# Expert weights of a mixture-of-experts stage loaded with rows of one matrix spread over the partitions in another order

## The chip, the cores and the metric

The kernel runs on one core of one Trainium2 chip. The metric is the device time of one execution, in microseconds (us). "Before" was run three times; the median is 1492.98 us, the runs lie between 1491.32 and 1493.7 us. One further reading, the profile, records a single execution instruction by instruction.

## The reference

Two blocks of a neural network work one after the other on 256 tokens of 1024 numbers each, all in float32: first a Conformer/Mamba-2 block with a convolutional feed-forward part, then a block with two attentions and a two-level mixture of experts. Only the mixture is touched by the change:

```python
def hierarchical_moe(h, w_group, b_group, w_expert, b_expert, w_gate, w_up, w_down):
    t = h.reshape(B * S, D)                       # 256 x 1024
    g_prob = jax.nn.softmax((t @ w_group) + b_group)         # 4 groups, the best one is taken
    g_w, g_idx = lax.top_k(g_prob, 1)
    e_w, e_idx = lax.top_k(e_prob, EXPERT_TOPK)   # 2 of the group's 8 experts
    ...
    xs = t[tok]                                   # tokens sorted by expert
    hid = jax.nn.silu(lax.ragged_dot(xs, w_gate, sizes)) * lax.ragged_dot(xs, w_up, sizes)
    out = lax.ragged_dot(hid, w_down, sizes)
    y = jnp.zeros_like(t).at[tok].add(out * weights[order][:, None])
```

There are 32 experts. `w_gate` and `w_up` of one expert are 1024 x 512, `w_down` is 512 x 1024: three matrices of 2 MB (2.097 million bytes) each, 96 in all, 201 million bytes. The dimension that a matrix product sums over (1024 for gate and up, 512 for down) may be taken in any order, if both factors use the same one.

## The kernel before, in words

The program is written by hand: each engine has its own list of instructions, in a fixed order, and semaphores tie the lists together. Nothing is scheduled automatically. The stages run in the order of the reference. Up to the mixture, weights stream through two buffers (`dense`), loaded by the SyncE queue (SP), one matrix slice ahead of TensorE (PE).

The mixture works on pairs of experts, 16 pairs, up to 64 tokens for each expert. For one pair, PE does:

- `gather` (line 909): 48 small bfloat16 matmuls pick the pair's tokens out of `hpart` (three bfloat16 parts of the float32 activations) by a 0/1 matrix `sel`; the result, with the features on the partitions, goes to `xe` by ScalarE (ACT, line 1228).
- `gate_up` (line 927): 16 matmuls for gate and 16 for up with each of the two halves of PE's columns for one expert, 128x64 weights from `xe` against 128x512 of `gate_slot` and `up_slot`. That is 32 rows of the trace for gate and 32 for up. Gate also has to wait for `gate_in`, up for `up_in`, the arrivals of the loads.
- VectorE (DVE) multiplies silu(gate) by up (`hidden`, line 1768) into `hid`, with tokens on the partitions; `turn_hidden` (line 948) transposes `hid` in four blocks of 128 columns, ACT copies it to `hidT` (line 1240).
- `down` (line 927 too, both call the helper `both`): 32 matmuls with `hidT` and `down_slot`.
- `spread` (line 972): 16 matmuls bring the two experts' outputs back to the tokens, and DVE adds them to `yacc` (line 1761).

Two pairs form a turn of a loop. PE's order in a turn (`two_pairs`) is: gate and up of the even pair, `hid` transposed, gather of the odd pair, down of the even pair, gate and up of the odd pair, spread of the even pair, `hid` transposed, down of the odd pair, gather of the next even pair, spread of the odd pair.

SP loads the weights in one queue, in order (`refill`): gates of pair p+1 when the gates of p-1 have been used, ups of pair p when the ups of p-1 have been used, downs of pair p when the downs of p-1 have been used. Gates have two buffers (`gate_slot[0]` in `arena`, `gate_slot[1]` is the two `dense` buffers), ups and downs have one each; every buffer is a pair of 16 KB per partition. The gates and ups of pair 0 are loaded much earlier, ahead of the loads for the `qk` projection; the downs of pair 0 and the gates of pair 1 while the routing is computed.

How a matrix lies in its buffer is set at lines 339 to 341: partition p holds the rows 8p to 8p+7 of gate and up, and 4p to 4p+3 of down, which are one piece of 16 KB in memory. So the k-th matmul of gate sums over the rows k, 8+k, 16+k and so on. To match this, `read_h` (line 1210, ACT) writes the activations permuted into `hrest`, and `hidden` (line 1768, DVE) reads and writes with a stride of 4 elements.

Of the kernel before, what the change touches and what calls it, by code (L numbers as in the profile page):

```python
# [22 lines left out]
P = 128  # L23
F32 = mybir.dt.float32
I32 = mybir.dt.int32
ALU = mybir.AluOpType
ACT = mybir.ActivationFunctionType
AX_X = mybir.AxisListType.X
ds = bass.ds
# [4 lines left out]
KD = D // P  # L34
# [76 lines left out]
SLOT = 4096  # L111
# [10 lines left out]
def program(nc, x, params, consts, final_rows, w_in, w_conv_out, w_ssm_out, w_o, w_up, w_down, w_ada, w_in2, w_pm, w_pd, w_out2,  # L122
            w_route, w_gate_e, w_up_e, w_down_e, out):
    with ExitStack() as ctx:
# [3 lines left out]
        def sem(name):  # L128
            return ctx.enter_context(nc.semaphore(name))

        def v3(ap, b):
            return ap.rearrange("p (a b) -> p a b", b=b)
# [21 lines left out]
        gate_slot = [[expert[0], expert[1]], [dense[0][:], dense[1][:]]]  # L154
        up_slot, down_slot = [expert[2], expert[3]], [expert[4], expert[5]]
# [10 lines left out]
        def carve(base, n):  # L166
            at[0] += n
            return base[:, at[0] - n:at[0]]
# [48 lines left out]
        hrest = v3(sc2_t[:], D)  # L217
# [5 lines left out]
        sgate, hid, hidT = (carve(hT_t, DE) for _ in range(3))  # L223
        sel = v3(carve(hT_t, 2 * TT * CAP).bitcast(BF16), 2 * TT * CAP)
        out_t = v3(hT_t[:], D)
        o, w = CON["att_mask"][0], sum(CON[n][1] for n in ("att_mask", "cos", "sin"))
# [34 lines left out]
        bank = [ctx.enter_context(nc.psum_tensor(f"bank{b}", [P, 512], F32)) for b in range(8)]  # L261
# [4 lines left out]
        def sem_(name):  # L266
            if name not in sems:
                sems[name] = sem(name)
            return sems[name]
# [4 lines left out]
        gate_in = [[sem(f"gate_in{r}_{e}") for e in range(2)] for r in range(2)]  # L274
        up_in, down_in = ([sem(f"{n}_in{e}") for e in range(2)] for n in ("up", "down"))
# [57 lines left out]
        def rows(w):  # L333
            return w.rearrange("(k p) n -> p k n", p=P)

        wi, wco, wso, wo_, wdn = rows(w_in), rows(w_conv_out), rows(w_ssm_out), rows(w_o), rows(w_down)
        wada, wi2, wpm, wpd, wo2 = rows(w_ada), rows(w_in2), rows(w_pm), rows(w_pd), rows(w_out2)

        wge = w_gate_e.rearrange("e (p k) n -> p e (k n)", p=P)
        wue = w_up_e.rearrange("e (p k) n -> p e (k n)", p=P)  # L340
        wde = w_down_e.rearrange("e (p k) n -> p e (k n)", p=P)
        wup2 = w_up.rearrange("(k p) (h n) -> p k h n", p=P, h=2)
        wglu2 = w_in[:, 0:2 * D].rearrange("(k p) (h n) -> p k h n", p=P, h=2)

# [7 lines left out]
        def _(sp):  # L352
# [73 lines left out]
                if u < 2:  # L426
                    load_ada(10 + u)

            def load_expert(slot, arrival, w, e, pair):

                src = w[:, ds(pair * 2 + e, 1), :].rearrange("p e n -> p (e n)")
                sp.dma_start(slot, src).then_inc(arrival, 16)

            def load_gates(r, pair):
                for e in range(2):
                    load_expert(gate_slot[r][e], gate_in[r][e], wge, e, pair)

            def load_ups(pair):
                for e in range(2):
                    load_expert(up_slot[e], up_in[e], wue, e, pair)  # L440

            def load_downs(pair):
                for e in range(2):
                    load_expert(down_slot[e], down_in[e], wde, e, pair)

            load_gates(0, 0)
            load_ups(0)
            for u, c in enumerate((0, 512, 1536, 2048)):
                load("qk", u, flat, wi2[:, :, c:c + 512])
# [6 lines left out]

            wait_all_read(sp, "out2")
            load_downs(0)

            sp.wait_ge(tile_done, TILE["out2", 3] + 1)  # L460
            load_gates(1, 1)
            sp.wait_ge(sem_("masked"), 16)
            sp.dma_start(final_g, final_rows).then_inc(final_in, 16)

            def refill(r, pair, v, gates=True):


                if gates:
                    sp.wait_ge(sem_("gate_used"), v)
                    load_gates(r, pair + 1)  # L470
                sp.wait_ge(sem_("up_used"), v)
                load_ups(pair)
                sp.wait_ge(sem_("down_used"), v)
                load_downs(pair)
# [538 lines left out]
        def _(act):  # L1013
            f = nc.scalar.activation
            own = Own(act, act_step)
# [82 lines left out]
            for rnd, (name, u) in enumerate(ROUNDS):  # L1098
# [6 lines left out]
                for c in range(TT):  # L1105
                    n = 2 * rnd + c
# [96 lines left out]
            act.wait_ge(sem_("r2_ssq"), 1)  # L1203

            def read_h(c):

                dst = hrest[:, c, :].rearrange("p (m i) -> p m i", m=KD)
                for half in range(2):
                    act.wait_ge(sem_("htok_done"), 2 * half + c + 1)
                    own.do(f(dst[:, :, half * 64:(half + 1) * 64],  # L1210
                             bank[2 * c + half][:].rearrange("p (i m) -> p m i", m=KD), ACT.Copy))
                f(hpart[0][:, c, :], hrest[:, c, :], ACT.Copy).then_inc(sem_("part_ready"), 1)

            read_h(0)
            act.wait_ge(sem_("route_exp"), 1)
            f(r_exp, r_exp, ACT.Exp).then_inc(sem_("route_exped"), 1)
            read_h(1)
            act.wait_ge(sem_("route_exp"), 2)
            f(r_e2, r_e2, ACT.Exp).then_inc(sem_("route_exped"), 1)
# [62 lines left out]
        def _(dve):  # L1282
            V = nc.vector
            own = Own(dve, dve_step)
            do = own.do
            stt, ts, tt = V.scalar_tensor_tensor, V.tensor_scalar, V.tensor_tensor
# [64 lines left out]
            with dve.Fori(0, 3) as i:  # L1351
                own.turns(i, 28, 3)
                for t in range(4):
                    b = wait_tile(dve, "xbc", t, i)
                    for m in range(2):
                        j = i * 8 + (2 * t + m)
                        src = b[:, m * T:(m + 1) * T].unsqueeze(1)
# [23 lines left out]
            for t in range(8):  # L1381
                b = wait_tile(dve, "xtok", t)
                c, q = t // 4, t % 4
# [231 lines left out]
            for t in range(8):  # L1615
                b = wait_tile(dve, "swap", t)
                dst = qk[:, 2 * t:2 * t + 2, :]
# [14 lines left out]
            for a in range(16):  # L1632
                r = a % 2
# [130 lines left out]
            def hidden(v):  # L1764
                dve.wait_ge(sem_("gate_silu"), v + 1)
                dve.wait_ge(sem_("up_used"), v + 1)

                tt(hid.rearrange("p (k i) -> p i k", k=4), sgate.rearrange("p (i k) -> p i k", k=4),  # L1768
                   bank[3][:].rearrange("p (i k) -> p i k", k=4), ALU.mult).then_inc(sem_("hid_ready"), 1)

            def read_second_half(r, v):
                dve.wait_ge(sem_("down_used"), v + 1)
# [2 lines left out]
            def two_pairs(own, pair, v, more):  # L1775
                hidden(v)
                if more:
                    select(own, 0, pair + 2, v + 2)
                read_second_half(0, v)
                hidden(v + 1)  # L1780
                add_spread(v)
                if more:
                    select(own, 1, pair + 3, v + 3)
                read_second_half(1, v + 1)
                add_spread(v + 1)
# [112 lines left out]
```

## Time and profile before

| | us |
|---|---|
| median of three runs | 1492.98 |
| the profiled execution, its own time | 1493.7 |
| its span, first to last instruction | 1491.9 |
| PE busy | 1397.0 (94%) |
| DVE busy | 610.3 (41%) |
| ACT busy | 234.2 (16%) |

The mean granted clock of TensorE is 0.975 of full speed. The profile's page divides the span into 40 slices of 37.3 us. The mixture begins near 1003 us (slice 27) and ends near 1468 us (slice 39); the routing ahead of it and the prefetches belong to slices 26 and 18. In the slices rows each digit is a share in tenths; the GB/s row tells what the DMA engines moved. Engine rows: PE is the matmuls, PEld the weight loads beside them.

### The profile page before, as it was taken

To read this page: it belongs to the slowest core of one execution; us is meant where nothing else is said; L and a number is where in the kernel's file an instruction comes from. 1 tells how busy PE (TensorE), PEld (TensorE's weight loads), DVE (VectorE), ACT (ScalarE), POOL (GpSimd) and SP (SyncE) were. 2 spreads that over 40 slices of the span, in tenths; PEclk is the share of its full clock that TensorE was granted. 3 is DMA by queue.
4 is the path that set the end of the run, shared out by engine and by line. 5 is a ranking of instruction groups with operands and counts; after the bars stand their busy time and mean duration, and the time that the engine had idled before them with its cause. 6 is when DMAs were issued, how large, how long until landed. Compare 5 with 4: busy or idle time off the path is not lost.

```text
span 1491.9 us, 18688 instructions
## 1 busy us (share of the span) xinstructions
PE 1397.0 (94%) x7116; PEld 1005.1 (67%) x7116; DVE 610.3 (41%) x1254; ACT 234.2 (16%) x434; POOL 49.4 (3%) x59
## 2 busy tenths in 40 slices
PE   6999999999898999998899999959999999999994
PEld 5888888888787888887684778834443444444442
DVE  2653488984215777701303444261220321221212
ACT  2211132200102000001201331031111111111011
POOL 0001002000000000000000000020000000000000
PEclk9999999999999999999799999969999999999997
DMA  5453333343355888759234133259999999999970
GB/s 199 160 169 113 114 114 113 129 138 129 113 177 202 298 284 279 230 149 344 91 124 163 57 114 113 81 215 376 428 429 428 429 428 428 428 429 429 429 290 32
DMA packets 124109, 350.24 MB, mean 235 GB/s; under 512 B 5136, under 2 KB 66576, under 8 KB 111760
## 3 DMA queue, kind: packets, MB, share of 16 engines
q1 hardware_dynamic: 121824, 348.17, 61.2%
q10 hardware_dynamic: 2224, 1.23, 0.3%
q8 instruction: 42, 0.69, 0.2%
q14 instruction: 19, 0.16, 0.0%
HBM read 348.34 MB, written 1.05 MB: 234 GB/s over the span
## 4 chain that ended last, share of the span: by engine, by line
PE 86%; DMA 7%; DVE 5%; issue 1%; ACT 1%; SPq 0%; DVEq 0%; ACTq 0%
PE bank L581 42%; PE bank L927 18%; DMA arena<-in_w_up 6%; PE bank L772 5%; PE bank L972 4%; PE bank L852 3%; PE bank L909 2%; PE bank L796 2%; PE bank L616 2%; PE bank L678 1%; PE bank L811 1%; PE bank L610 1%; PE bank L750 1%; DVE stat L1308 1%; PE bank L715 1%
## 5 line engine op out<-in xcount | busy, mean ns | idle before, releaser
L581 PE MATMUL bank<-hT,dense 128*128 128x256 f32 x2112 | 466.5, 383 | 7.9 <-ACT hT L1033 7.9
L581 PEld LDWEIGHTS bank<-hT,dense 128*128 128x128 f32 x2112 | 403.4, 192 | 64.2 <-issue 9.2
L927 PE MATMUL bank<-arena,scratch 128*64 128x512 f32 x768 | 168.2, 594 | 5.3 <-DMA arena<-in_w_up 3.9
L581 PE MATMUL bank<-arena,dense 128*128 128x256 f32 x768 | 168.2, 382 | 3.9 <-ACT arena L1033 3.9
L581 PEld LDWEIGHTS bank<-arena,dense 128*128 128x128 f32 x768 | 147.0, 192 | 24.6 <-issue 4.3
L927 PEld LDWEIGHTS bank<-arena,scratch 128*64 128x64 f32 x768 | 57.1, 137 | 111.4 <-issue 111.3
L927 PE MATMUL bank<-arena,hT 128*64 128x512 f32 x512 | 113.4, 595 | 0.0
L1768 DVE TENSOR_TENSOR hT<-hT,bank 128x512 f32<-128x512 f32 x16 | 16.6, 1039 | 219.8 <-PE bank L927 219.8
L1400 DVE SCALAR_TENSOR_TENSOR arena<-arena,par 128x256 f32<-128x256 f32 x240 | 98.7, 489 | 0.0
L927 PEld LDWEIGHTS bank<-arena,hT 128*64 128x64 f32 x512 | 35.4, 137 | 66.1 <-issue 63.9
L772 PE MATMUL bank<-region,dense 128*128 128x256 f32 x352 | 76.7, 380 | 0.0
L772 PEld LDWEIGHTS bank<-region,dense 128*128 128x128 f32 x352 | 66.7, 190 | 8.9
L1530 DVE SCALAR_TENSOR_TENSOR scratch<-arena,small,scratch 128x512 f32<-128x512 f32 x84 | 67.9, 809 | 3.0
L972 PE MATMUL bank<-region 128*128 128x256 f32 x256 | 62.2, 391 | 0.8 <-DVE region L1773 0.8
L852 PE MATMUL bank<-hT,dense 128*128 128x256 f32 x256 | 61.2, 385 | 0.0
L972 PEld LDWEIGHTS bank<-region 128*128 128x128 f32 x256 | 44.7, 189 | 19.5 <-issue 6.5
L1761 DVE TENSOR_TENSOR scratch<-scratch,bank 128x512 f32<-128x512 f32 x64 | 44.0, 687 | 33.7 <-PE bank L972 33.7
L927 PE MATMUL bank<-dense,scratch 128*64 128x512 f32 x256 | 56.3, 592 | 0.0
L852 PEld LDWEIGHTS bank<-hT,dense 128*128 128x128 f32 x256 | 46.5, 190 | 10.2 <-issue 5.0
L909 PEld LDWEIGHTS bank<-hT,region 128*128 128x128 bf16 x768 | 45.9, 101 | 10.9 <-issue 10.8
L909 PE MATMUL bank<-hT,region 128*128 128x128 bf16 x768 | 48.0, 225 | 5.0 <-DVE hT L1750 5.0
L1773 DVE COPY region<-bank 128x512 f32<-128x512 f32 x16 | 11.1, 692 | 98.4 <-PE bank L927 98.4
(255 smaller groups left out, 1047.9 us busy)
## 6 DMA issues: line engine op xcount, KB each, us to landing
arena<-in_w_up SPq DMA_DIRECT2D x32, 2048.0 KB, 17.2
arena<-in_w_down SPq DMA_DIRECT2D x32, 2048.0 KB, 14.9
dense<-in_w_in SPq DMA_DIRECT2D x24, 2048.0 KB, 8.0
arena<-in_w_gate SPq DMA_DIRECT2D x16, 2048.0 KB, 12.8
dense<-in_w_gate SPq DMA_DIRECT2D x16, 2048.0 KB, 17.3
arena<-in_w_ada SPq DMA_DIRECT2D x12, 2048.0 KB, 8.2
dense<-in_w_ffn_up SPq DMA_DIRECT2D x22, 1024.0 KB, 7.9
dense<-in_w_ffn_down SPq DMA_DIRECT2D x8, 1408.0 KB, 7.1
```

Of the source, the lines that this page charges most:

```text
L581: last = mm(b[:, m, :], chunk(k, m), src[:, k, :], start=k == 0, stop=k == k_n - 1)
L616: last = mm(bank[7][:, 0:T], ones, scr2[:, k, :], start=k == 0, stop=k == KD - 1)
L772: last = mm(b[:, m, :], w[:, k, :], act_t[:, k, :], start=k == 0, stop=k == KF - 1)
L796: last = mm(b[:], hT[:, k, c * P:(c + 1) * P], w[:, k, :], start=k == 0, stop=k == KD - 1)
L852: last = mm(b[:, m, :], w[:, k, (a % 4) * P:(a % 4 + 1) * P], hT[:, k, :], start=k == 0, stop=k == KD - 1)
L909: last = mm(bank[m // 4][:, (m % 4) * 2 * CAP:(m % 4 + 1) * 2 * CAP], hpart[n][:, c, m * P:(m + 1) * P], sel[:, r, c * 2 * CAP:(c + 1) * 2 ...
L927: last = mm(dst[e * CAP:(e + 1) * CAP, :], tokens(k, e), w[e][:, k, :], start=k == 0, stop=k == k_n - 1)
L972: last = mm(b[:, m, :], oute[:, r, j * P:(j + 1) * P], selT[:, r, :], start=True, stop=True)
L1400: stt(conv_o[:, k, :], glu_v[:, k, ds(i, T)], par_at("conv_w", i + k * CK), conv_o[:, k, :], ALU.mult, ALU.add).then_inc(sem_("tap"), 1)
L1530: ins = stt(acc, w[:, k, :], cact[:, k:k + 1], acc, ALU.mult, ALU.add)
L1761: tt(yacc[:, 2 * q:2 * q + 2, :], yacc[:, 2 * q:2 * q + 2, :], v3(bank[6 + q % 2][:], T), ALU.add).then_inc(sem_("y_added"), 1)
L1768: tt(hid.rearrange("p (k i) -> p i k", k=4), sgate.rearrange("p (i k) -> p i k", k=4), bank[3][:].rearrange("p (i k) -> p i k", k=4), ALU. ...
```

## The change

Partition p of a buffer now holds the rows p, 128+p, 256+p and so on of the matrix: eight rows of 512 numbers for gate and up, four rows of 1024 numbers for down. The activations and `hid` keep their natural order for that, so the two strided accesses go.

```diff
-        wge = w_gate_e.rearrange("e (p k) n -> p e (k n)", p=P)
-        wue = w_up_e.rearrange("e (p k) n -> p e (k n)", p=P)
-        wde = w_down_e.rearrange("e (p k) n -> p e (k n)", p=P)
+        wge = w_gate_e.rearrange("e (k p) n -> p e k n", p=P)
+        wue = w_up_e.rearrange("e (k p) n -> p e k n", p=P)
+        wde = w_down_e.rearrange("e (k p) n -> p e k n", p=P)
...
-            def load_expert(slot, arrival, w, e, pair):
-                src = w[:, ds(pair * 2 + e, 1), :].rearrange("p e n -> p (e n)")
-                sp.dma_start(slot, src).then_inc(arrival, 16)
+            def load_expert(slot, arrival, w, k, e, pair):
+                src = w[:, ds(pair * 2 + e, 1), :, :].rearrange("p e k n -> p (e k) n")
+                sp.dma_start(v3(slot, SLOT // k), src).then_inc(arrival, 16)
...
             def read_h(c):
-                dst = hrest[:, c, :].rearrange("p (m i) -> p m i", m=KD)
                 for half in range(2):
                     act.wait_ge(sem_("htok_done"), 2 * half + c + 1)
-                    own.do(f(dst[:, :, half * 64:(half + 1) * 64],
-                             bank[2 * c + half][:].rearrange("p (i m) -> p m i", m=KD), ACT.Copy))
+                    own.do(f(hrest[:, c, half * 512:(half + 1) * 512], bank[2 * c + half][:], ACT.Copy))
...
             def hidden(v):
-                tt(hid.rearrange("p (k i) -> p i k", k=4), sgate.rearrange("p (i k) -> p i k", k=4),
-                   bank[3][:].rearrange("p (i k) -> p i k", k=4), ALU.mult).then_inc(sem_("hid_ready"), 1)
+                tt(hid, sgate, bank[3][:], ALU.mult).then_inc(sem_("hid_ready"), 1)
```

The calls pass k = 8 (`KD`) for gate and up and 4 for down. No instruction is added, removed or moved on any engine. On SP's queue, inside the loop over the pairs, there stands before (the name after the arrow is the matrix read, the numbers are partitions x elements of one transfer):

```order
L432 DMA arena<-in_w_down 128x4096 x2
L432 ISA
L432 DMA dense<-in_w_gate 128x4096
L432 ISA
L432 DMA dense<-in_w_gate 128x4096
L432 DMA arena<-in_w_up 128x4096 x2
```

and now, at the same place:

```order
L431 DMA arena<-in_w_down 128x4x1024 x2
L431 ISA
L431 DMA dense<-in_w_gate 128x8x512
L431 ISA
L431 DMA dense<-in_w_gate 128x8x512
L431 DMA arena<-in_w_up 128x8x512 x2
```

The same transfers of the same 2 MB are issued in the same order; a partition's 16 KB now come from four or eight places.

## Rows read from the trace of the kernel before

**Rows 1.** The page: PE busy, and GB/s moved in 40 slices

```profile
PE 1397.0 (94%) x7116; PEld 1005.1 (67%) x7116; DVE 610.3 (41%) x1254; ACT 234.2 (16%) x434; POOL 49.4 (3%) x59
GB/s 199 160 169 113 114 114 113 129 138 129 113 177 202 298 284 279 230 149 344 91 124 163 57 114 113 81 215 376 428 429 428 429 428 428 428 429 429 429 290 32
```

**Rows 2.** The page: packets, and DMA issues (count, KB each, median us to landing)

```profile
DMA packets 124109, 350.24 MB, mean 235 GB/s; under 512 B 5136, under 2 KB 66576, under 8 KB 111760
arena<-in_w_up SPq DMA_DIRECT2D x32, 2048.0 KB, 17.2
dense<-in_w_in SPq DMA_DIRECT2D x24, 2048.0 KB, 8.0
```

**Rows 3.** Chain of waits, 990 to 1492 us, in time order (start, us, what)

```profile
1060.42 13.91 PE bank L927 x64
...
1118.15 13.91 PE bank L927 x64
1132.74 18.25 DMA arena<-in_w_up
...
1191.36 18.43 DMA arena<-in_w_up
...
1367.67 18.36 DMA arena<-in_w_up
1386.16 7.09 PE bank L927 x32
...
1411.80 13.91 PE bank L927 x64
...
1456.09 7.04 PE bank L927 x32
```

**Rows 4.** Waits, 1000 to 1460 us (us in total, times, longest)

```profile
PE bank L927 <- DMA arena<-in_w_up: 3.9, 5, 0.9
```

**Rows 5.** SP's issues in order of time (start, us, engine, line)

```profile
1009.93 1.57 SPq L432 DMA_DIRECT2D arena<-in_w_gate  x2
```

**Rows 6.** Windows: start:end, length, PEclk, DMA share, GB/s

```profile
12.00:14.00 2.00, 1.00 1.09 375
38.00:40.00 2.00, 1.00 1.05 409
443.00:446.00 3.00, 1.00 1.09 356
448.00:456.00 8.00, 0.73 1.05 386
703.00:711.00 8.00, 0.71 1.05 387
888.00:892.00 4.00, 1.00 1.01 410
1100.00:1400.00 300.00, 1.00 1.01 429
```

**Rows 7.** The same with PE's busy time and count after the length

```profile
712.00:714.00 2.00, 1.95 (x5) 0.50 0.22 82
724.00:726.00 2.00, 2.00 (x6) 0.50 0.00 0
726.00:728.00 2.00, 2.00 (x6) 0.50 0.00 0
728.00:730.00 2.00, 2.00 (x11) 0.97 0.00 0
1386.00:1388.00 2.00, 1.84 (x10) 1.00 0.94 401
```

**Rows 8.** Timeline around 722 us (start, us, ..., idle before and its releaser)

```profile
722.60 42.68 PE L581 MATMUL bank<-hT,dense 128*128 128x256 f32 x184 [3.97 <-ACT hT L1033]
```

**Rows 9.** Groups by line, DVE, 1000 to 1470 us (busy, mean ns, idle)

```profile
L1768 DVE TENSOR_TENSOR hT<-hT,bank 128x512 f32<-128x512 f32 x16 | 16.6, 1039 | 219.8 <-PE bank L927 219.8
L1773 DVE COPY region<-bank 128x512 f32<-128x512 f32 x16 | 11.1, 692 | 98.4 <-PE bank L927 98.4
```

**Rows 10.** Groups by line, ACT, 960 to 1470 us

```profile
L1244 ACT ACTIVATE region<-bank 128x512 f32<-128x512 f32 x16 | 9.6, 597 | 100.7 <-PE bank L927 100.7
L1210 ACT ACTIVATE scratch<-bank 128x512 f32<-128x512 f32 x4 | 2.4, 592 | 1.0 <-PE bank L884 0.9
```

More of the change, by code:

```diff
@@ L427, in _ @@
                     load_ada(10 + u)
-            def load_expert(slot, arrival, w, e, pair):
-                src = w[:, ds(pair * 2 + e, 1), :].rearrange("p e n -> p (e n)")
-                sp.dma_start(slot, src).then_inc(arrival, 16)
+            def load_expert(slot, arrival, w, k, e, pair):
+                src = w[:, ds(pair * 2 + e, 1), :, :].rearrange("p e k n -> p (e k) n")
+                sp.dma_start(v3(slot, SLOT // k), src).then_inc(arrival, 16)
             def load_gates(r, pair):
                 for e in range(2):
-                    load_expert(gate_slot[r][e], gate_in[r][e], wge, e, pair)
+                    load_expert(gate_slot[r][e], gate_in[r][e], wge, KD, e, pair)
             def load_ups(pair):
                 for e in range(2):
-                    load_expert(up_slot[e], up_in[e], wue, e, pair)
+                    load_expert(up_slot[e], up_in[e], wue, KD, e, pair)
             def load_downs(pair):
                 for e in range(2):
-                    load_expert(down_slot[e], down_in[e], wde, e, pair)
+                    load_expert(down_slot[e], down_in[e], wde, 4, e, pair)
             load_gates(0, 0)
```

## The prediction

> **What bounds the kernel now.** I read the page first. PE is busy 94% of the span, but in the twelve slices of the mixture the DMA row stands at 428 to 429 GB/s [rows 1], far above anything else in the kernel, and a window of 300 us there shows a DMA share of 1.01 [rows 6]: the engines have no pause. Which of the two bounds is read from the chain of waits [rows 3]. From 1060.42 to 1118.15 us it runs over PE alone: a turn of two pairs takes PE 57.73 us of its own work. From 1132.74 us on every turn has a piece of DMA that ends in an up load, at 1150.99, 1209.79 and so on to 1386.03 us, four turns apart from the first, so 58.76 us each. Twelve loads of 2.097 MB in 58.76 us are 428 GB/s. So the load stream sets the pace, and PE is only 1 us a turn behind it: it waits for up loads five times, at most 0.9 us, 3.9 us in all [rows 4], always in the odd pair (5, 7, 9, 11, 13). Whatever makes the loads slower counts in full; whatever makes PE or DVE faster is worth nothing there.
>
> How long the stream is: SP issues its first load, the gates of pair 2, at 1009.93 us [rows 5], and the ups of pair 13 end at 1386.03. In between lie gates 2 to 14 and ups 1 to 13, two loads a pair, 52 loads, and downs 1 to 12, 24 loads. 76 x 2.097 MB at 429 GB/s are 371.5 us; measured are 376.1, the rest being the start. So the stream has no hole in which a slower load could hide. After the up matmuls of pair 13 (7.09 us from 1386.16) the chain is all PE to the end, save short pieces.
>
> **The change part by part.**
>
> *Packets.* A piece of 16 KB for each partition becomes eight pieces of 2 KB (gate, up) or four of 4 KB (down). Today 124109 - 111760 = 12349 packets are not under 8 KB [rows 2], and 96 loads x 128 partitions are 12288 of these. I expect 64 x 1024 + 32 x 512 = 81920 packets in their place.
>
> *Price of a load in 2 KB pieces.* The weights of the other stages already come so. Where several such loads are queued one behind another, the trace shows 386 GB/s for 8 us and 387 GB/s for another 8 us, at a share of 1.05 [rows 6]. That is the mixture's situation: an up load lands 17.2 us after its issue, against 8.0 us for a lone 2 MB load of the projections [rows 2], so there is always a queue. 2.097 MB at 387 GB/s take 5.419 us, at 429 GB/s 4.889: 0.530 us more for 896 more packets, 0.59 ns each. Check on 1 KB pieces: 2048 packets, 1920 more, would give 6.02 us or 348 GB/s; the trace has 356 [rows 6]. Near enough, and a little on the cheap side.
>
> *Price of a load in 4 KB pieces.* 384 more packets at 0.59 ns are 0.227 us: 5.116 us, 410 GB/s. The lone load of exactly this shape (`proj_moba`) has 410 over 4 us, its start included [rows 6].
>
> Bounds for both: a lone 2 KB load reaches 409 in its middle [rows 6]; 0.239 us a load, and in proportion 0.102 for down. The other end is 375, where 2 KB pieces ran beside a load of 128-byte pieces [rows 6]; 0.703 and 0.301 us. I take 387, since it is queued and stable in two places.
>
> The Trainium skill ("DMA: Bandwidth & Descriptors", on why small descriptors are slow) charges about three cycles of an internal bus for each packet on this chip; with 32 bytes a cycle that is an estimate of 67/64 for 2 KB against 515/512 for 16 KB, or 412 GB/s, and by it the loads would cost some 12.5 us instead of my sum. The queued rows of 387 GB/s say more is lost.
>
> *On the path.* Up to the ups of pair 13: 52 x 0.530 = 27.6 us, and 24 x 0.227 = 5.4 us, together +33.0 us. A turn becomes 58.76 + 8 x 0.530 + 4 x 0.227 = 63.9 us. Can it be DMA-bound throughout, and is nothing else late? SP issues each load when its buffer is free. With loads as the bound, the ups of p+1 are issued about 7 us after those of p land, while downs p and gates p+2 (21 us) are still ahead in the queue: the engines stay fed. The even ups come 31.9 us after the odd ones, and PE, which has 25.5 us of work between (from 1386.16 + 7.09 to the middle of the piece at 1411.80) after 7.1 us of up matmuls, is ready for them at 32.6: still one wait a turn, now 6 us long. At the end: the ups of pair 15 are issued 39.6 us after ups 13 landed (1411.80 + 13.91), behind downs 14, and land near 54, needed near 58; the downs of 15 land near 65 and are needed near 70 (1456.09 - 1386.16). So the tail is as before, 1493.7 - 1386.0 us, and moves as a whole.
>
> *The clock.* A stall of 6 us is new, and the trace shows what one does. PE begins again at 722.60 us after 3.97 us idle [rows 8], and the granted clock is at half (1.2 of 2.4 GHz) until about 728.1 us (0.97 in 728 to 730 [rows 7]); behind another pause it is at half in 712 to 714 too. After today's 0.8 us stall it is 1.00 [rows 7]. So each new stall makes the up matmuls behind it start at half: 5.5 us at half lose 2.7 us. Inside the stream that is free (57.73 + 2.7 = 60.5 of 63.9 us; the stall shrinks to some 3.4 us, still about what the row at 722 had). Behind the last stall, pair 13, it is on the path: +2.7 us, with 0 and 7.1 us (all 7.09 us of up matmuls at half) as ends.
>
> *The multiply of `hid`.* 1039 ns with its stride of 4; the plain copy of the same size from the same memory takes 692 ns [rows 9]. 0.35 us less, 16 times, at PE's wait before the transposes. In the stream it only lengthens the wait for the loads. After pair 13 it is on the path once, in pair 14: in pair 15 the spread of pair 14 covers it. -0.35 us.
>
> *ACT's read of the activations.* 592 ns strided, and 597 for plain ones of this size [rows 10]: nothing.
>
> *Prefetches.* Gates and ups of pair 0 take 4 x 0.53 = 2.1 us longer, and the two `qk` loads behind them end near 716 instead of 714 us; PE wants them at 722.60 [rows 8], so 6 us of cover remain. Downs 0, gates 1 end some 1.5 us later, near 991, long before pair 0's down matmuls. Nothing.
>
> Sum: +33.0 + 2.7 - 0.35 = +35.4 us. On the profiled execution's own 1493.7 us that is 1529.1; that execution is 0.7 us above the median, so 1528.4 us, taken as 1528.5.
>
> **The rivals.**
>
> *A. Cheaper packets.* The lone loads' 409 GB/s holds for the queue as well. 52 x 0.239 + 24 x 0.102 = 14.9, with the clock and `hid` 17.2 us: 1510 us. For it: the lone load shows that the engines can do it for 2 us. Against: both queued stretches, four times as long each.
>
> *B. No difference, on the other side.* A load costs by its bytes alone from 2 KB up, and what now looks like the price of packets belongs to the earlier stages. Then the loads keep 429 GB/s, and only 0.35 us of `hid` in the tail is gained: 1492.6 us. It decides as soon as a 2 KB load takes 4.9 us. The Trainium skill has this rule ("DMA: Bandwidth & Descriptors", Specifications: line rate needs transfers of at least 512 B). Against: 356, 387, 410 and 429 GB/s for 1, 2, 4 and 16 KB stand in order of size, and the share is at 1.05 in the slow ones, so it isn't lack of work.
>
> *C. Dearer packets.* Pieces now step 256 KB (gate, up) or 512 KB (down) through memory, and many come to the same part of it. At 375 GB/s: 52 x 0.703 + 24 x 0.301 = 43.8 us, with the rest 46.1: 1539 us. The Trainium skill (same page, "Latency and other measured facts") reports 207 instead of 214 GB/s for copies with a pitch of 512 KB, 3%. Against it here: `proj_moba`, which steps 512 KB as well, ran at 410.
>
> **How the numbers follow.** The forecast 63%, A 15%, C 13%, B 9%. The forecast's own range is 1522 to 1534 us (no clock loss and 4 KB pieces at full rate below; 380 GB/s or the clock's far end above). The range given, 1508 to 1541, takes in A and C and leaves out B. No change is within 0.2%, 3 us. Faster 0.02, within 0.2% 0.07, slower 0.91.
>
> **What would show it.** Some 194,000 packets instead of 124,109. 385 to 395 GB/s in the mixture's slices; near 400 if A, 429 if B. In the chain, turns of 63.9 us, each with a DMA piece ending in an up load; in the waits PE behind `in_w_up` for some 15 to 40 us in all instead of 3.9, and the granted clock at half behind each stall. L1768 (1763 now) near 0.7 us. The time up to 1003 us unchanged. Wrong would be: a wait for downs or gates, holes in the DMA, turns that end in PE, or a tail from pair 13 on that is longer by more than 3 us.

## The result

The changed kernel takes 1532.07 us (median of four runs, 1528.59 to 1534.28), the kernel before 1493.34 us on the same occasion (1491.32 to 1494.83): 38.7 us more, a ratio of 1.0254 (95% interval 1.0241 to 1.0269). Forecast were +35.4 us, 1528.5 us, range 1508 to 1541. Run again twice beside other kernels, the changed kernel gave 1.0238 (1.0222 to 1.0255) and 1.0230 (1.0216 to 1.0244), +35.6 and +34.9 us.

The page of the changed kernel, to be held against [rows 1, 2]:

```profile
PE 1411.9 (92%) x7116; PEld 1010.3 (66%) x7116; DVE 605.7 (40%) x1254; ACT 234.2 (15%) x434; POOL 49.4 (3%) x59
GB/s 189 160 165 110 111 111 130 145 110 156 114 212 179 300 271 253 205 192 288 110 120 100 110 110 110 231 182 394 397 394 393 393 394 397 394 393 393 394 309 31
DMA packets 193741, 350.24 MB, mean 229 GB/s; under 512 B 5136, under 2 KB 66576, under 8 KB 193680
arena<-in_w_up SPq DMA_DIRECT2D x32, 2048.0 KB, 19.2
```

The bytes are the same, the packets are 193741 instead of 124109: 69632 more, which is exactly 81920 - 12288. The mixture's slices move 393 to 397 GB/s instead of 428 to 429. PE's share falls from 94 to 92%, DVE's busy time by 4.6 us, and the kernel is slower.

The chain of waits of the changed kernel, last third (start, us, what), against [rows 3]:

```profile
1147.47 19.71 DMA arena<-in_w_up
...
1337.16 21.56 DMA arena<-in_w_up
1358.85 8.78 PE bank L926 x32
...
1402.87 19.71 DMA arena<-in_w_up
1422.71 9.40 PE bank L926 x32
...
1494.61 7.04 PE bank L926 x32
```

The picture is the one of before with longer steps. Every turn of two pairs ends in an up load; from 1167.18 (1147.47 + 19.71) to 1422.58 us there are four turns, 63.85 us each; 63.9 were forecast. One subtraction more gives the whole stream, from its first load (SP's issues of the changed kernel: start, us, engine, line, what) to the landing of the ups of pair 13:

```profile
1013.39 1.61 SPq L431 DMA_DIRECT2D arena<-in_w_gate  x2
1020.22 3.75 SPq L431 DMA_DIRECT2D arena<-in_w_up  x2
1031.29 0.92 SPq L431 DMA_DIRECT2D arena<-in_w_down  x2
1038.31 8.29 SPq L431 DMA_DIRECT2D dense<-in_w_gate  x2
1046.69 10.39 SPq L431 DMA_DIRECT2D arena<-in_w_up  x2
```

1422.58 - 1013.39 = 409.2 us, and 1386.03 - 1009.93 = 376.1 us before [rows 3, 5]: the stream grew by 33.1 us. Behind it are 1530.8 - 1422.58 = 108.2 us instead of 105.9: 2.3 us more. Ahead of it the profiled execution is 3.5 us later than that of before. 33.1 + 2.3 + 3.5 = 38.9 us, the difference of the two spans (first to last instruction, 1530.8 and 1491.9 us).

### The profile page after: what moved, and what is told of

Read it like the earlier page. It is cut to its first block, busy times and chain, and to the rows that moved or that the text cites. A ratio compares the mean times of both kernels' runs of the same rounds, so it can differ in the third digit from the quotient of the medians.

```text
span 1530.8 us, 18688 instructions
## 1 busy us (share of the span) xinstructions
PE 1411.9 (92%) x7116; PEld 1010.3 (66%) x7116; DVE 605.7 (40%) x1254; ACT 234.2 (15%) x434; POOL 49.4 (3%) x59
## 2 busy tenths in 40 slices
DMA packets 193741, 350.24 MB, mean 229 GB/s; under 512 B 5136, under 2 KB 66576, under 8 KB 193680
## 4 chain that ended last, share of the span: by engine, by line
PE 82%; DMA 10%; DVE 5%; SPq 2%; issue 1%; ACT 1%; DVEq 0%; ACTq 0%
PE bank L580 41%; PE bank L926 16%; DMA arena<-in_w_up 9%; PE bank L771 5%; PE bank L971 3%; PE bank L851 3%; PE bank L795 2%; PE bank L908 2%; SPq L431 2%; PE bank L615 2%; PE bank L677 1%; PE bank L810 1%; PE bank L609 1%; PE bank L749 1%; DVE stat L1304 1%
## 5 line engine op out<-in xcount | busy, mean ns | idle before, releaser
L580 PEld LDWEIGHTS bank<-hT,dense 128*128 128x128 f32 x2112 | 402.5, 191 | 63.9 <-issue 9.2
L926 PE MATMUL bank<-arena,scratch 128*64 128x512 f32 x768 | 179.5, 626 | 31.4 <-DMA arena<-in_w_up 30.0
L926 PEld LDWEIGHTS bank<-arena,scratch 128*64 128x64 f32 x768 | 60.4, 144 | 145.8 <-issue 145.8
L1763 DVE TENSOR_TENSOR hT<-hT,bank 128x512 f32<-128x512 f32 x16 | 11.0, 688 | 257.2 <-PE bank L926 257.2
L926 PEld LDWEIGHTS bank<-arena,hT 128*64 128x64 f32 x512 | 35.4, 137 | 66.1 <-issue 63.9
L1757 DVE TENSOR_TENSOR scratch<-scratch,bank 128x512 f32<-128x512 f32 x64 | 44.0, 688 | 36.1 <-PE bank L971 36.1
```

The lines of the kernel that those rows point to most:

```text
L580: last = mm(b[:, m, :], chunk(k, m), src[:, k, :], start=k == 0, stop=k == k_n - 1)
L926: last = mm(dst[e * CAP:(e + 1) * CAP, :], tokens(k, e), w[e][:, k, :], start=k == 0, stop=k == k_n - 1)
L1757: tt(yacc[:, 2 * q:2 * q + 2, :], yacc[:, 2 * q:2 * q + 2, :], v3(bank[6 + q % 2][:], T), ALU.add).then_inc(sem_("y_added"), 1)
```

## The experiments

In each the stream is measured in the trace as above, from SP's issue of the gates of pair 2 to the landing of the ups of pair 13. The time of before beside each group of runs is 1494.24 us for the first four, 1496.17 for the next four, 1496.49 and 1495.67 for the last two pairs. That spread, and that of the stages ahead of the stream, is some 3 us; so the streams, which lie within 1 us of each other where they are the same, are the sharper measure.

### One half of the loads at a time

Gates and ups in 2 KB pieces, downs as before:

```diff
-        wde = w_down_e.rearrange("e (k p) n -> p e k n", p=P)
+        wde = w_down_e.rearrange("e (p k) n -> p e k n", p=P)
```

(against the changed kernel; `hidden` is that of before.)

> Only gates and ups come in pieces of 2 KB, downs keep 16 KB; the hid multiply keeps its stride, the activations are read in natural order. Theory P (each piece more than before costs some 0.59 ns of the load stream, and the stream sets the pace): 52 gate and up loads ahead of the last wait x 0.530 us = +27.6 us, and +2.7 us for the half clock behind the last stall: +30.3 us, 1523.6 us. Queued 2 KB loads at 387, 16 KB at 429 GB/s: 400 GB/s in the mixture. Rival (the 4 KB pieces or the strides gone are what costs): near the kernel before.

Measured: 1525.95 us, +31.7, ratio 1.0219 (1.0199 to 1.0238). The stream's two ends and the rate in the mixture:

```profile
1012.89 1.54 SPq L431 DMA_DIRECT2D arena<-in_w_gate  x2
...
1396.82 19.76 DMA arena<-in_w_up
...
1100.00:1350.00 250.00, 0.96 1.04 400
```

The stream takes 403.7 us, 27.6 more than before, the forecast to a tenth; the rate is the 400 GB/s that 387 and 429 make together. The whole time is 1.4 us above the +30.3 that were expected. (The window's columns are start:end, length, granted clock, DMA share, GB/s.)

The other half, downs in 4 KB pieces, gates and ups as before (`wge` and `wue` with `(p k)`, `read_h` of before):

> Only downs come in pieces of 4 KB, gates and ups keep 16 KB; the hid multiply is plain, the activations are read permuted. Theory P: 24 down loads x 0.227 us = +5.4 us, -0.35 us for hid, and between 0 and +2.7 us for the clock, as the stall of an odd pair is then only some 1.9 us long: +5.0 to +7.8 us, 1498.3 to 1501.1 us. Together with the run that changes gates and ups alone it should make up the whole change (+33.0 us of loads). Rival (4 KB pieces cost nothing beside 16 KB): within 1 us of the kernel before.

Measured: 1501.42 us, +7.2, ratio 1.0053 (1.0035 to 1.0071). The stream:

```profile
1010.64 0.88 SPq L431 DMA_DIRECT2D arena<-in_w_gate  x2
...
1374.30 17.58 DMA arena<-in_w_up
```

1391.88 - 1010.64 = 381.2 us, +5.1 (5.4 forecast). The halves add up: 27.6 + 5.1 = 32.7 of the 33.1 us, and 31.7 + 7.2 = 38.9 against 38.7 us. Neither half makes the other dearer.

### Count of pieces or distance between them

Rival C said that the pieces are dear because they lie 256 or 512 KB apart. Two kernels with the same pieces in the same number and two transfers a buffer, one with the pieces close together:

```diff
+                src = w[:, ds(pair * 2 + e, 1), :].rearrange("p e (b a n) -> p (e b) a n", a=2, n=SLOT // k)
+                for a in range(2):
+                    sp.dma_start(dst[:, a * (k // 2):(a + 1) * (k // 2), :], src[:, :, a, :]).then_inc(arrival, 16)
```

The first transfer brings the even rows of a partition's 16 KB, the second the odd ones, and the matmuls take the blocks in the order that fits. The other kernel has the pieces apart: its two transfers are the two halves of the changed kernel's rows (`src[:, part, :]`).

> Pieces of 2 KB (gate, up) and 4 KB (down) as in the change, but a partition's pieces lie beside each other in memory as in the kernel before: a buffer is filled by two transfers, one for the even and one for the odd rows of the partition's 16 KB, and the matmuls take the blocks in the order that fits. Hid and activations as before. To be held against its partner with pieces 256 or 512 KB apart, also two transfers a buffer. Theory P (the count of pieces alone): both alike within 3 us, near +36 us (1529 us), a bit more for the doubled count of transfers. Theory M (the step of 256 or 512 KB through memory costs): this one is faster than its partner by much of the 33 us; if all of it is M, this one is at 1493 to 1498 us.

> The changed kernel with two transfers a buffer, rows 0 to 3 and 4 to 7 of the eight (or 0, 1 and 2, 3 of the four): pieces of 2 and 4 KB, 256 and 512 KB apart in memory. The partner of the run with near pieces. Theory P: within 3 us of that partner and within 3 us of the changed kernel (1532 us). Theory M: slower than the partner by 10 us or more. If the doubled count of transfers costs by itself, both are slower than the changed kernel.

Measured: near 1531.72 us (1.0259, 1.0239 to 1.0279), far 1529.77 us (1.0244, 1.0224 to 1.0263). Both profiles count 195279 packets. The near kernel, whose transfers read the same 16 KB runs as the kernel before, is no faster. The streams: near

```profile
1011.20 3.44 SPq L434 DMA_DIRECT2D arena<-in_w_gate  x4
...
1404.14 15.99 DMA arena<-in_w_up
```

and far

```profile
1010.59 3.52 SPq L434 DMA_DIRECT2D arena<-in_w_gate  x4
...
1404.56 15.97 DMA arena<-in_w_up
```

These are 408.9 and 409.9 us. The changed kernel has 409.2 here and 409.8 and 409.1 in its two repetitions below, so the two don't differ beyond what one kernel does. Distance costs nothing that these traces show, and neither does doubling the number of transfers. What stays the same where the cost stays the same is the count of pieces, or, as each load's bytes are the same, their size. What inside the path of a load takes the time isn't shown.

### The ladder of sizes

Three kernels more: all loads in 8 KB pieces (`a=2` below, for all three matrices), all in 4 KB pieces (`a=4` for gate and up, downs as in the change), and gates and ups in 1 KB by two transfers of half the columns each, with downs in 4 KB. The permutations of the activations and of `hid` follow the views.

```diff
+        wge = w_gate_e.rearrange("e (a p k) n -> p e a (k n)", p=P, a=2)
...
+                    for h in range(2):
+                        sp.dma_start(v3(slot, DE)[:, :, h * 256:(h + 1) * 256],
+                                     src[:, :, h * 256:(h + 1) * 256]).then_inc(arrival, 16)
```

> All loads in pieces of 8 KB (two runs of each matrix per partition), activations and hid permuted to match. Theory P, 0.59 ns for each piece more: 128 more pieces a load = 0.076 us, 76 loads = +5.8 us, clock 0 to +2.7: 1500 to 1503 us, 422 GB/s. Rival (a fixed loss as soon as a partition's 16 KB aren't one piece): near the +33 us of the change.

> All loads in pieces of 4 KB. Theory P: 384 more pieces a load = 0.227 us, 76 loads = +17.3 us, clock +2.7, hid -0.35: +19.6 us, 1513.9 us, 410 GB/s in the mixture. Rival (a threshold between 2 and 4 KB): no slower than with 8 KB.

> Gates and ups in pieces of 1 KB (two transfers a buffer, each half of the columns), downs in 4 KB. Theory P: 1920 more pieces = 1.136 us a load by 0.59 ns, or 0.99 by the 356 GB/s that the trace of before shows for such pieces: 52 loads = +51 to +59 us, downs +5.4, clock +2.7, hid -0.35: +59 to +67 us, 1553 to 1561 us. Rival (2 KB already is where another limit begins): much steeper, above 1580 us.

Measured: 1500.97 us (+4.8, 1.0042, 1.0027 to 1.0058), 1512.55 us (+16.4, 1.0118, 1.0101 to 1.0135) and 1561.54 us (+65.4, 1.0443, 1.0423 to 1.0463). Expected were +5.8 to +8.5, +19.6 and +59 to +67: in whole times the first two came out 1 and 3 us low. For the streams, first and last row of 8 KB,

```profile
1010.50 1.98 SPq L431 DMA_DIRECT2D arena<-in_w_gate  x2
...
1372.92 19.25 DMA arena<-in_w_up
```

of 4 KB,

```profile
1009.11 2.05 SPq L431 DMA_DIRECT2D arena<-in_w_gate  x2
...
1382.93 19.34 DMA arena<-in_w_up
```

and of 1 KB:

```profile
1010.69 6.15 SPq L433 DMA_DIRECT2D arena<-in_w_gate  x4
...
1439.19 11.86 DMA arena<-in_w_up
```

The law of the prediction is 0.59 ns of stream for each piece more, from two numbers of the trace of before (387 and 429 GB/s). Held against all streams (the rates are read from windows of 1100 to 1350 us):

| pieces of gate and up / down | stream, us | more than before | by 0.59 ns a piece | GB/s |
|---|---|---|---|---|
| 16 / 16 KB (before) | 376.1 | | | 429 |
| 8 / 8 KB | 381.7 | 5.6 | 5.8 | 422 |
| 16 / 4 KB | 381.2 | 5.1 | 5.4 | 423 |
| 4 / 4 KB | 393.2 | 17.1 | 17.3 | 410 |
| 2 / 16 KB | 403.7 | 27.6 | 27.6 | 400 |
| 2 / 4 KB (the change) | 409.2 | 33.1 | 33.0 | 394 |
| 1 / 4 KB | 440.4 | 64.3 | 64.5 | 367 |

The two columns agree within 0.3 us in every row; traces of the same loads differ by more than that (376.1 and, in the kernel of the next section, 376.6 us with the loads of before; 408.9 to 409.9 with 2 and 4 KB pieces), so part of the closeness is luck. The cost is linear in the count from 128 to 2048 pieces a load; of the sizes tried, 1, 2, 4 and 8 KB, none is free beside 16 KB.

### The strides that the change removed

The kernel before with the multiply in natural order and the stride on PE:

```diff
-                    last = tr(bank[2][:, k * P:(k + 1) * P], hid[:, k * P:(k + 1) * P], ident)
+                    last = tr(bank[2][:, k * P:(k + 1) * P], hid.rearrange("p (i k) -> p k i", k=4)[:, k, :], ident)
```

> The kernel before with the hid multiply in natural order, 0.69 instead of 1.04 us, and the stride of 4 moved into PE's transposes of hid. Loads as before. The stream sets the pace: -0.35 us once in the tail, so no difference, 1494 us. If the transposes with a stride take longer than their 0.6 us, up to +1 us. Rival (the multiply is on the path of every pair): 16 x 0.35 = -5.6 us, 1488 us.

Measured: 1495.72 us against 1496.17 (1.0001, 0.9990 to 1.0012). No difference, though the multiply went from 1039 to 687 ns in all 16 pairs (groups by line, columns as in [rows 9]):

```profile
L1767 DVE TENSOR_TENSOR hT<-hT,bank 128x512 f32<-128x512 f32 x16 | 11.0, 687 | 221.6 <-PE bank L927 221.6
```

How much there was to hide is read from the transposes, where PE waits for the multiply. It waits in the even pair alone (start, us, what; the wait in brackets), before

```profile
1075.51 0.66 PE L948 MATMUL bank<-con,hT 128*128 128x128 f32 x4 [0.83 <-DVE hT L1768]
```

and in this run

```profile
1075.76 0.75 PE L948 MATMUL bank<-con,hT 128*128 128x128 f32 x4 [0.49 <-DVE hT L1767]
```

In the odd pair it waits for it in neither kernel. PE's own turn, from the transposes of pair 0 to those of pair 2, went from 57.73 to 57.48 us, while the turn with the loads stayed near 58.7. So the rival's 5.6 us are excluded: at most 0.25 us a turn, 2 us in all, could have shown if PE had been the bound. The interval, 1.5 us down to 1.8 us up, would not resolve much less than that. The strided read of the activations was not changed here; it takes 592 ns in the kernel before and in the changed one.

### The half clock behind a stall

The changed kernel, PE granted clock around the last wait for ups (start:end, length, PE busy and count, clock, DMA share, GB/s):

```profile
1422.00:1424.00 2.00, 1.29 (x4) 0.50 1.01 404
1424.00:1426.00 2.00, 2.00 (x6) 0.50 1.04 416
1426.00:1428.00 2.00, 2.00 (x8) 0.65 1.01 403
1428.00:1430.00 2.00, 2.00 (x12) 1.00 1.04 416
```

PE had been idle for 4.56 us. Its up matmuls then take 9.40 us instead of 7.09; 2.7 us more were forecast, 2.3 are measured. Is that also 2.3 us of time? A filler of constant matmuls keeps PE busy in the stall:

```diff
+                for _ in range(fill):
+                    mm(bank[7][:], ident, con_t[:, 0:512], start=True, stop=True)
                 for e in range(2):
                     pe.wait_ge(up_in[e], v * 16 + 16)
```

> The changed kernel once more, as the partner of the run with the filled stalls: 1530 to 1534 us.

> The changed kernel, with seven matmuls (128x128 against 128x512 of constants, 0.43 us each, 3.0 us) that PE does between the gate and the up matmuls of each odd pair but the last, where it otherwise waits for the ups; their result isn't used. Theory clock (the stall puts the granted clock to half, and the up matmuls of pair 13 behind it are late on the path): PE stays busy, the clock stays at 1.00, these up matmuls take 7.1 instead of 8.4 to 9.6 us, and the time falls by 1.3 to 2.5 us against the changed kernel. Rival (the clock falls for another reason or costs nothing on the path): no difference, or up to 3 us slower where the filler overruns the arrival.

Measured: 1532.06 us for the changed kernel, 1535.95 with seven fillers, 3.9 us slower. The fillers were sized wrongly by me: 0.43 us is what one of the experts' 16 up matmuls adds (7.09 us for all), and each of those fills half of PE's columns. A filler that fills all of them takes 0.9 us. All seven:

```profile
1417.92 6.28 PE L939 MATMUL bank<-con 128*128 128x512 f32 x14
1424.13 7.09 PE L926 MATMUL bank<-arena,scratch 128*64 128x512 f32 x32
```

There is no wait left between them, PE's own turn had become 63.7 us, and PE was the bound: the up matmuls of pair 13 begin 1424.13 - 1010.82 = 413.3 us after the stream, against 1422.71 - 1013.39 = 409.3 in the changed kernel. The clock did stay at 1.00. So once more, with six:

> The changed kernel a third time, as the partner of the run with shorter fillers on the same chip: 1530 to 1534 us.

> As the run with filled stalls, but six matmuls of filler. They turned out to take 0.9 us each (seven rows pairs took 6.28 us), so seven made PE's own turn 63.7 us long, as long as the loads', and the ups were waited for nowhere. Six take some 5.3 us: PE's turn is 62.8 of 63.9 us, which leaves about 1 us of waiting for the ups in an odd pair. Theory clock: no half clock, up matmuls 7.1 us behind each wait, the up matmuls of pair 13 end 1.5 to 2.7 us earlier after the stream's start than in the changed kernel, and the time is that much lower. Rival: no difference.

Measured: 1530.53 and 1531.27 us (1.0230, 1.0216 to 1.0244, and 1.0239, 1.0225 to 1.0253): no difference. The trace of the filled kernel (timeline; the wait in brackets):

```profile
1414.11 5.42 PE L939 MATMUL bank<-con 128*128 128x512 f32 x12
1420.42 7.09 PE L926 MATMUL bank<-arena,scratch 128*64 128x512 f32 x32 [0.90 <-DMA arena<-in_w_up]
```

The half clock is gone, and from the up matmuls of pair 13 to the down matmuls of pair 15 the filled kernel needs 1490.01 - 1420.42 = 69.6 us, the changed kernel in the run beside it 1494.24 - 1422.31 = 71.9. 2.3 us are gained there. They are lost again behind it. The last down matmuls, in the chains of the kernel with six fillers, of the one with seven, and of the changed kernel beside them:

```profile
1490.01 7.04 PE bank L926 x32
1493.72 7.04 PE bank L926 x32
1494.24 7.04 PE bank L926 x32
```

From there to the end of the spans (1528.1, 1532.1 and 1530.3 us) it takes 38.1, 38.4 and 36.1 us. In the eleven other traces of this case this last stretch, which no experiment touches, lies between 35.6 and 36.4. So the longer end belongs to the filled kernels, both of them, and isn't scatter; why it is there stays open. With seven fillers the sum comes out: 4.0 us later at pair 13, 2.3 gained by the clock, 2.2 lost at the end, 3.9 in all. With six, gain and loss cancel.

That the stall puts the clock to half, and that this costs 2.3 us at that place, is shown. What it makes of the whole time isn't shown by these two runs, as the filler brings a cost of its own.

## Why the prediction was right, point by point

*What bounds.* As read: the load stream. The waits of PE for up loads went from 3.9 us to 30.0 (15 to 40 forecast), and now they begin in the first pairs (waits of the changed kernel, as [rows 4]; total, times, longest):

```profile
PE bank L926 <- DMA arena<-in_w_up: 30.0, 8, 6.8
```

The stall of a turn was forecast to shrink to 3.4 us; it is 3.7 to 4.9 from the third turn on. The clock took some 1.3 to 2.5 us from PE's up matmuls (8.4 to 9.6 instead of 7.1 us) where 2.7 were put, and the sum of the turn left out that PE waits 0.35 us less for the multiply.

*Price of 2 and 4 KB pieces.* Forecast were 27.6 and 5.4 us; measured, each alone, are 27.6 and 5.1. The choice that mattered was 387 GB/s of the queued loads instead of 409 in the middle of a lone one; with 409 (rival A) the stream would have grown by 14.9 us. So the comparison that held was the stretch of the trace with the same queue. Why a lone load is faster for 2 us isn't known, so the choice was a well-founded one between two rows, not a derivation. The range of the forecast alone, 1522 to 1534 us, has a lower end that its terms don't give: without the clock's loss and with 4 KB pieces at full rate they add up to +27.3 us, 1520 us. The range given is not touched by that.

*Rival B.* A load doesn't cost by its bytes alone from 2 KB up: 8 KB pieces already cost 5.6 us of 376. By the Trainium skill ("DMA: Bandwidth & Descriptors", Specifications) 512 B are enough for line rate; here the trace disagrees, with 394 against 429 GB/s. The three cycles per packet of the same page of the Trainium skill ("Why small descriptors are slow (HBM only)") gave an estimate of 12.5 us; the measured 33.1 are more than twice that.

*Rival C.* The distance of a partition's pieces is excluded by the near and far pair, 408.9 and 409.9 us. The prediction leaned here on a figure for something else: the Trainium skill ("DMA: Bandwidth & Descriptors", "Latency and other measured facts") reports the 3% for copies between HBM tensors whose rows lie 512 KB apart from one partition to the next. In the change neighbouring partitions lie 2 or 4 KB apart, and only the pieces of one partition 256 or 512 KB.

*The stream without holes.* The DMA share is 1.04, and the rate that of the pieces' sum. But SP's part went otherwise than I had it: its issues, which the prediction took to end at once, last up to 12 us for a pair of loads and are 2% of the whole chain instead of 0% (see the last section). The rate didn't suffer by it.

*Clock and hid.* +2.7 - 0.35 us were forecast for the tail, 2.3 us are in the profile; that the two agree so closely is partly luck. The clock's part measures 9.40 - 7.09 = 2.3 us and `hid` takes 0.35 off; from the up matmuls of pair 13 to the down matmuls of pair 15 that is 71.9 instead of 69.9 us. The remaining 0.4 us are in the last stretch, which varies by as much. The multiply takes 688 ns (0.69 forecast). For the whole time the clock's part isn't proved, as said.

*Prefetches.* No cost, as forecast. The profiled execution of the changed kernel is 3.3 us late when the first of them is issued, and 3.0 us late when, behind them, SP issues the load of `proj_moba` (888.52 instead of 885.48 us).

*What was missed.* "The time up to 1003 us unchanged" doesn't hold for the profiled execution: the stream begins 3.5 us later. It is not a cost of the loads. Two of SP's issues, before:

```profile
398.06 0.37 SPq L377 DMA_DIRECT2D dense<-in_w_o  x1
675.98 3.58 SPq L432 DMA_DIRECT2D arena<-in_w_gate  x2
```

and in the changed kernel:

```profile
400.88 0.37 SPq L376 DMA_DIRECT2D dense<-in_w_o  x1
679.26 4.45 SPq L431 DMA_DIRECT2D arena<-in_w_gate  x2
```

The gates of pair 0 are the first load that the change touches. By then 3.3 of the 3.5 us are there, 2.8 of them at 398 us already. Part of them is clock: from 380 to 390 us the mean granted clock is 0.66 instead of 0.83. The other two traces of the changed kernel and that of `gate_up_2k` show the same 0.66 and begin their streams at 1012.62 to 1013.07 us; the filled kernels, whose work up to there is the same, show 0.83 and begin at 1010.82 and 1011.04, against 1009.93 before. What decides between the two I can't say, nor whether the kernel before has both.

So the 3.3 us between the forecast +35.4 and the +38.7 of the first comparison aren't accounted for. The two repetitions, +35.6 and +34.9, lie on the forecast, but their profiled executions begin the stream late too, and it is the kernel before that took 2.3 to 3.2 us more on those occasions (1496.49 and 1495.67 instead of 1493.34 us). The mechanism and the stream are as forecast; that a whole time lies on the forecast to a few tenths is luck.

## What to carry to other kernels

Where a weight stream is the bound, lay each partition's share in memory as one run, and permute the small operands instead, even at the price of strided reads on VectorE: here 17 us (4 KB pieces) and 33 us (2 and 4 KB) stand against strides that cost nothing measurable while the loads are the bound. Price a piece from a stretch of the same trace where loads of that size queue up, and count the pieces; the loss was linear, 0.59 ns a piece. And ask of any access that looks clumsy whether the bound engine waits for it at all.

## What the runs showed of the hardware

SP's issue of a load isn't free when the queue is long in pieces. Before, two loads of 16 KB pieces are issued in some 0.9 us, and a small load of 512 KB, `final_g`, in 0.4 us:

```profile
968.10 0.44 SPq L463 DMA_DIRECT2D con<-in_final_g  x1
1035.20 0.86 SPq L432 DMA_DIRECT2D dense<-in_w_gate  x2
1041.91 0.81 SPq L432 DMA_DIRECT2D arena<-in_w_up  x2
```

With 2 KB pieces the same two pairs take 8.29 and 10.39 us (the rows of SP's issues above), and at `final_g`, behind four of the experts' loads, SP stood for 13.59 us:

```profile
973.43 13.59 SPq L462 DMA_DIRECT2D con<-in_final_g  x1
```

It isn't the number of pieces in the load being issued: the gates at 1013.39 us, with nothing queued ahead, were issued in 1.61 us. SP seems to be held until pieces issued earlier are done. That is inferred, not tested. It cost nothing here that the traces show, as SP has nothing else to do and the DMA share stayed at 1.04. A kernel in which the issuing engine also computes might feel it. That wasn't tried.

In the trace of before, queued loads of 2 KB pieces run at 386 and 387 GB/s and a lone one reaches 409 for 2 us [rows 6]. I have no cause for the difference.
